# Opening of a two-layer decoder trunk: full-row loads, an early silu table, idle products and re-ordered splits

### What does this kernel compute?

```python
D_MODEL, SEQ, DEPTH, D_FF = 1024, 512, 2, 2816
def swiglu(x, w_gate, w_up, w_down):
    return (jax.nn.silu(x @ w_gate) * (x @ w_up)) @ w_down
...
    for i in range(DEPTH):
        ff1 = swiglu(x, ffn_w_gate[i, 0], ffn_w_up[i, 0], ffn_w_down[i, 0])
        x = layer_norm(ALPHA * x + 0.5 * ff1, ln_g[i, 0], ln_b[i, 0])
        ...   # i == 0: sliding-window attention (rotary on q, k) and spatial gating; i == 1: short convolution
        x = layer_norm(ALPHA * x + mix, ln_g[i, 1], ln_b[i, 1])
        ff2 = swiglu(x, ffn_w_gate[i, 1], ffn_w_up[i, 1], ffn_w_down[i, 1])
        x = layer_norm(ALPHA * x + 0.5 * ff2, ln_g[i, 2], ln_b[i, 2])
        x = x + (p[i] @ ple_w_proj[i]) * jax.nn.sigmoid(x @ ple_w_gate[i])
```

### What was edited?

- x is loaded by one transfer, and slabs 0 and 1 by one each. ScalarE rounds both halves of x, then the four pieces of slab 0, then the two halves of slab 1.
- ScalarE runs a one-column silu before it waits for x, so that the silu table is loaded there.
- kz is cleared first on GpSimd and has a semaphore of its own. TensorE begins with 26 products of kz by itself (128 x 128 by 128 x 194, float32) into a bank that is not in use.
- In tile 1 TensorE waits for the low parts of slab 1 by halves, and not for the whole slab.
- VectorE splits slabs 2 and 3 one behind the other in tile 0 (before: one in tile 0, one in tile 1).
- The rotary work on VectorE lies in six pieces at tiles 7 to 12 (before: four at tiles 6, 8, 10 and 12), and ScalarE makes the tables at tile 13, not 11.

```diff
--- before.py
+++ after.py
@@ -94,7 +94,7 @@
             s, free = n - grown_at, grown_at
         else:
             s, free = slot[n - RAW - GROWN], n - RAW - GROWN + 1
-        load.append(slot.count(s) + (1 if s else 0))
+        load.append(slot.count(s) + 1)
         slot.append(s)
         after.append(free)
     return slot, after, load
@@ -226,12 +226,12 @@
 
         loaded = [sem(f"loaded{s}") for s in range(RAW + GROWN)]
         hi_ready, lo_ready, slab_used = sem("hi_ready"), sem("lo_ready"), sem("slab_used")
-        x_loaded = [sem(f"x_loaded{h}") for h in range(QUADS)]
-        head_loaded = [sem(f"head_loaded{i}") for i in range(HEAD)]
+        x_loaded = sem("x_loaded")
         head_hi, head_lo = sem("head_hi"), sem("head_lo")
 
-        second_loaded, second_hi, second_lo = sem("second_loaded"), sem("second_hi"), sem("second_lo")
+        second_hi, second_lo = sem("second_hi"), sem("second_lo")
         const_loaded, mixer_loaded, out_stored = sem("const_loaded"), sem("mixer_loaded"), sem("out_stored")
+        kz_cleared = sem("kz_cleared")
         setup_ready, angle_ready, table_ready = sem("setup_ready"), sem("angle_ready"), sem("table_ready")
         ident_ready, spatial_ready = sem("ident_ready"), sem("spatial_ready")
         dve_chain = sem("dve_chain")
@@ -327,7 +327,7 @@
             return FIRST_DOWN_BANKS if (layer, half) == (0, 0) else DOWN_BANKS
 
 
-        IDLE_BANK, AFTER_TURN = 6, 14
+        IDLE_BANK, AFTER_TURN, WARM_START = 6, 14, 26
         BEFORE_TURN = {(0, 1): 22, (0, 2): 0, (1, 0): 22, (1, 1): 38, (1, 2): 20}
 
         FIRST_BEFORE_TURN, FIRST_IDLE_BANK = 22, 0
@@ -381,24 +381,9 @@
 
         @block.sync
         def _(sp):
-            def load_x(h):
-                sp.dma_start(x[:, h * PER:(h + 1) * PER, :], xT[:, h * PER:(h + 1) * PER, :]).then_inc(x_loaded[h], 16)
-
-            def load_head(i):
-                c = slice(i * PIECE, (i + 1) * PIECE)
-                sp.dma_start(raw[0][:, c], weights[0][:, c]).then_inc(head_loaded[i], 16)
-
-
-            load_x(0)
-            load_head(0)
-            load_head(1)
-            load_x(1)
-            load_head(2)
-            load_head(3)
-
-            for half, signal in enumerate((second_loaded, loaded[1])):
-                c = slice(half * SLAB // 2, (half + 1) * SLAB // 2)
-                sp.dma_start(raw[1][:, c], weights[1][:, c]).then_inc(signal, 16)
+            sp.dma_start(x[:, :, :], xT).then_inc(x_loaded, 16)
+            for n in range(2):
+                sp.dma_start(raw[SLOT[n]][:, :], weights[n]).then_inc(loaded[SLOT[n]], 16)
             for n in range(2, N_SLABS):
                 if n >= RAW:
 
@@ -427,9 +412,9 @@
 
         @block.gpsimd
         def _(pool):
+            nc.gpsimd.memset(kz[:, :, :], 0.0).then_inc(kz_cleared, 1)
             nc.gpsimd.memset(eps[:, 0:1], LN_EPS).then_inc(setup_ready, 1)
             nc.gpsimd.memset(eps[:, 1:2], LN_EPS / ALPHA ** 2).then_inc(setup_ready, 1)
-            nc.gpsimd.memset(kz[:, :, :], 0.0).then_inc(setup_ready, 1)
             for g in "EM":
                 nc.gpsimd.memset(vz[g][:, :, :], 0.0).then_inc(setup_ready, 1)
             nc.gpsimd.memset(czT[:, :, :], 0.0).then_inc(setup_ready, 1)
@@ -466,17 +451,20 @@
                 nc.scalar.activation(warm_tile[:, warmed[0]:warmed[0] + 1], eps[:, 0:1], func)
                 warmed[0] += 1
 
+            act.wait_ge(setup_ready, 2)
+            warm(ACT.Silu)
+            act.wait_ge(x_loaded, 16)
             for h in range(QUADS):
-                act.wait_ge(x_loaded[h], 16)
                 k = slice(h * PER, (h + 1) * PER)
                 nc.scalar.activation(x_hi[:, k, :], x[:, k, :], ACT.Copy).then_inc(first_hi, 1)
+            act.wait_ge(loaded[0], 16)
+            for h in range(QUADS):
                 for i in (2 * h, 2 * h + 1):
-                    act.wait_ge(head_loaded[i], 16)
                     c = slice(i * PIECE, (i + 1) * PIECE)
                     nc.scalar.activation(w_hi[:, 0, c], raw[0][:, c],
                                          ACT.Copy).then_inc(head_hi if i < HEAD - 1 else hi_ready, 1)
-            for half, (arrived, signal) in enumerate(((second_loaded, second_hi), (loaded[1], hi_ready))):
-                act.wait_ge(arrived, 16)
+            act.wait_ge(loaded[1], 16)
+            for half, signal in enumerate((second_hi, hi_ready)):
                 c = slice(half * SLAB // 2, (half + 1) * SLAB // 2)
                 nc.scalar.activation(w_hi[:, 1, c], raw[1][:, c], ACT.Copy).then_inc(signal, 1)
             done[0] = 2
@@ -484,7 +472,7 @@
             def setup():
                 act.wait_ge(const_loaded, 16 * N_CONST)
 
-                act.wait_ge(setup_ready, 6)
+                act.wait_ge(setup_ready, 5)
                 nc.scalar.activation(ident_r[:, :], ident, ACT.Copy).then_inc(ident_ready, 1)
                 nc.scalar.activation(p_hi[:, :], p_raw[:, :], ACT.Copy).then_inc(p_hi_ready, 1)
 
@@ -506,7 +494,7 @@
                 for f in range(FT):
                     if f == 5:
                         setup()
-                    if f == 11:
+                    if f == 13:
                         rotary_tables()
                     for i, (done_signal, b) in enumerate(zip((gate_done, slab_used), WIDE_BANKS[f % 2])):
                         act.wait_ge(done_signal, f + 1)
@@ -656,6 +644,7 @@
                 act.wait_ge(q_turned, 1)
                 nc.scalar.activation(qT[:, :, :], tiles(QT_BANK, QT, MAIN), ACT.Copy).then_inc(qT_ready, 1)
                 act.wait_ge(k_turned, 1)
+                act.wait_ge(kz_cleared, 1)
                 for head in range(KV):
                     rows = slice(head * HEAD_DIM, (head + 1) * HEAD_DIM)
                     nc.scalar.activation(kz[rows, head, :], bank[KT_BANK][rows, 0:WIN], ACT.Copy).then_inc(kz_ready, 1)
@@ -811,17 +801,28 @@
                     link(nc.vector.tensor_scalar(ang[:, g * ROT_HALF:(g + 1) * ROT_HALF], inv_freq, posf[:, g:g + 1],
                                                  None, ALU.mult))
                 link(nc.vector.tensor_scalar(t, a, 1 / TWO_PI, None, ALU.mult))
+
+            def whole_turns():
+
                 link(nc.vector.tensor_scalar(t, t, MAGIC, None, ALU.add))
                 link(nc.vector.tensor_scalar(t, t, MAGIC, None, ALU.subtract))
                 link(nc.vector.tensor_scalar(hi, t, MAGIC * 4096, None, ALU.add))
                 link(nc.vector.tensor_scalar(hi, hi, MAGIC * 4096, None, ALU.subtract))
 
+            c1, c2, c3 = split_two_pi()
+
+            def reduce_by(parts):
+                for part, c in parts:
+                    link(nc.vector.scalar_tensor_tensor(out=a, in0=part, scalar=-c, in1=a, op0=ALU.mult, op1=ALU.add))
+
+            def coarse_angles():
+
+                link(nc.vector.tensor_tensor(lo, t, hi, ALU.subtract))
+                reduce_by(((hi, c1), (lo, c1)))
+
             def reduced_angles():
 
-                c1, c2, c3 = split_two_pi()
-                link(nc.vector.tensor_tensor(lo, t, hi, ALU.subtract))
-                for part, c in ((hi, c1), (lo, c1), (hi, c2), (lo, c2), (t, c3)):
-                    link(nc.vector.scalar_tensor_tensor(out=a, in0=part, scalar=-c, in1=a, op0=ALU.mult, op1=ALU.add))
+                reduce_by(((hi, c2), (lo, c2), (t, c3)))
 
             def table_angles():
 
@@ -841,7 +842,7 @@
                     dve.wait_ge(wide_hi, f + 1)
                     low(first_o_lo[:, f, :], wide[:, f % 2, 0, :], first_o_hi[:, f, :], wide_lo)
 
-                preparations = (angles, reduced_angles, table_angles, parameter_parts)
+                preparations = (angles, whole_turns, coarse_angles, reduced_angles, table_angles, parameter_parts)
                 for f in range(FT):
                     if f >= 2:
 
@@ -850,10 +851,10 @@
                         dve.wait_ge(wide_copied, 2 * f + i + 1)
                         nc.vector.tensor_tensor(wide[:, f % 2, i, :], bank[b][:, 0:WIN], wide_low[:, f % 2, i, :],
                                                 ALU.add).then_inc(wide_summed, 1)
-                    split_to(f + 2)
-
-                    if f >= 6 and f % 2 == 0 and f // 2 - 3 < len(preparations):
-                        preparations[f // 2 - 3]()
+                    split_to(max(f + 2, 3))
+
+                    if 7 <= f < 7 + len(preparations):
+                        preparations[f - 7]()
                     if f > 0:
                         inner_low(f - 1)
                     dve.wait_ge(wide_summed, 2 * f + 2)
@@ -1378,8 +1379,11 @@
             def first_ffn():
 
 
+                pe.wait_ge(kz_cleared, 1)
+                for _ in range(WARM_START):
+                    nc.tensor.matmul(bank[IDLE_BANK][:, 0:WIN], kz[:, 0, 0:P], kz[:, 1, :], start=True, stop=True)
                 for f in range(FT):
-                    if f > 0:
+                    if f > 1:
                         pe.wait_ge(lo_ready, f + 1)
                     if f >= 2:
 
```

(3 more changed lines are left out.)

### What does the profiler show before the change?

The page is one execution under the profiler, slowest core; times in us unless marked ns, Lnnn a source line. Parts: engine busy times, 40 slices in busy tenths (PEclk is TensorE's granted clock), DMA queues, the critical chain, the costliest instruction groups (busy, mean ns, idle before and its releaser), DMA issues.

```text
span 615.7 us, 7987 instructions; the slowest of 8 cores (609.4 to 615.7 us)
## 1 busy us (share of the span) xinstructions
PE 575.8 (94%) x3137; PEld 426.1 (69%) x3137; DVE 495.6 (80%) x531; ACT 422.9 (69%) x489; POOL 7.0 (1%) x14
## 2 busy tenths in 40 slices
PE   2899999999999989999999899999999989788996
PEld 2899999999988757556656556656575575455663
DVE  3578876765568878889888899889779989899895
ACT  4666656652458766777875877777757579799874
POOL 1001000000000010000000000000000000000000
PEclk9999999999999999999999999999999999799999
DMA  8999999756669554999999999999999999999940
GB/s 215 328 287 307 332 338 330 269 211 220 227 229 327 204 210 153 331 322 329 345 337 342 314 327 344 337 338 340 310 334 343 337 345 330 313 341 340 333 162 17
DMA packets 27974, 180.10 MB, mean 292 GB/s; under 512 B 4893, under 2 KB 5215, under 8 KB 6561
## 3 DMA queue, kind: packets, MB, share of 16 engines
q1 hardware_dynamic: 27937, 179.59, 87.4%
HBM read 179.31 MB, written 0.26 MB: 292 GB/s over the span
## 4 chain that ended last, share of the span: by engine, by line
PE 68%; DVE 19%; ACT 7%; DMA 3%; issue 2%; SPq 1%; DVEq 0%; ACTq 0%
DVE w_lo L780 14%; PE bank L1199 13%; PE bank L1201 13%; PE bank L1200 13%; PE bank L1398 9%; PE bank L1360 5%; ACT w_hi L461 5%; PE bank L1400 4%; PE bank L1467 3%; DMA raw<-weights 3%; PE bank L1362 2%; PE bank L1318 2%; PE bank L1266 1%; PE bank L1263 1%; ACT L466 1%
## 5 line engine op out<-in xcount | busy, mean ns | idle before, releaser
L780 DVE TENSOR_TENSOR w_lo<-raw,w_hi 128x2048 fp32r<-128x2048 f32 x167 | 377.7, 2287 | 38.8 <-ACT w_hi L461 38.0
L461 ACT ACTIVATE w_hi<-raw 128x2048 fp32r<-128x2048 f32 x167 | 314.0, 1908 | 13.7 <-PE bank L1201 9.0
L1398 PE MATMUL bank<-x_parts,w_hi 128*128 128x388 f32 x352 | 106.4, 371 | 13.6 <-DVE w_lo L785 11.5
L1199 PE MATMUL bank<-w_hi,x_parts 128*66 128x512 f32 (+3 forms) x288 | 112.4, 390 | 0.9 <-DVE w_lo L780 0.9
L1201 PE MATMUL bank<-w_hi,x_parts 128*66 128x512 f32 (+3 forms) x288 | 111.7, 388 | 0.0
L1200 PE MATMUL bank<-w_lo,x_parts 128*66 128x512 f32 (+3 forms) x288 | 111.6, 388 | 0.0
L1400 PE MATMUL bank<-x_parts,w_lo 128*128 128x194 f32 x352 | 90.4, 257 | 0.0
L1398 PEld LDWEIGHTS bank<-x_parts,w_hi 128*128 128x128 f32 x352 | 67.8, 193 | 15.2 <-issue 10.9
L1400 PEld LDWEIGHTS bank<-x_parts,w_lo 128*128 128x128 f32 x352 | 68.8, 195 | 0.0
L1199 PEld LDWEIGHTS bank<-w_hi,x_parts 128*66 128x66 f32 (+1 forms) x288 | 40.4, 140 | 25.4 <-DVE w_lo L780 2.1
L1201 PEld LDWEIGHTS bank<-w_hi,x_parts 128*66 128x66 f32 (+1 forms) x288 | 40.0, 139 | 25.2
(11 more groups left out here) (181 smaller groups left out, 557.9 us busy)
## 6 DMA issues: line engine op xcount, KB each, us to landing
raw<-weights SPq DMA_DIRECT2D x167, 1024.0 KB, 16.3
raw<-weights SPq DMA_DIRECT2D x4, 256.0 KB, 8.4
raw<-weights SPq DMA_DIRECT2D x2, 512.0 KB, 10.2
x<-xT SPq DMA_DIRECT2D x2, 388.0 KB, 6.3
sgu_gain<-sgu_gb SPq DMA_DIRECT2D x1, 512.0 KB
spatial_E<-sgu_wT SPq DMA_DIRECT2D x1, 264.0 KB
outT<-x SPq DMA_DIRECT2D x2, 128.0 KB, 2.0
spatial_M<-sgu_wT SPq DMA_DIRECT2D x1, 136.1 KB
```

The costliest lines, as they stand in the source:

```text
L461: nc.scalar.activation(w_hi[:, n % RING, :], raw[SLOT[n]][:, :], ACT.Copy).then_inc(hi_ready, 1)
L780: nc.vector.tensor_tensor(w_lo[SLOT[n]][:, :], raw[SLOT[n]][:, :], w_hi[:, s, :].bitcast(F32), ALU.subtract).then_inc(lo_ready, 1)
L1199: nc.tensor.matmul(out, a_hi, w_hi[:, n % RING, c], start=start, stop=False)
L1398: nc.tensor.matmul(bank[b][:, 0:2 * WIN], w_hi[:, f % RING, c], x_parts[:, k, :, :].rearrange("p s t -> p (s t)"), start=(k == 0), stop=False)
```

### What were the times without the change?

| | |
|---|---|
| median of 3 runs | 640.14 us (615.86, 640.14, 672.59) |
| profiled execution, its own time | 617.51 us |
| its span, slowest core | 615.7 us (cores 609.4 to 615.7) |
| PE busy | 575.8 us (94%) |
| DVE busy | 495.6 us (80%) |
| ACT busy | 422.9 us (69%) |
| read from HBM | 179.31 MB, 292 GB/s over the span |
| chain that ended last | PE 68%, DVE 19%, ACT 7%, DMA 3% |

### Faster or slower?

Change in run time: -0.45%.

The changed kernel takes 613.13 us (median of 5 runs, 612.48 to 613.51). Its ratio to the kernel before is 0.9955, 95% interval 0.9942 to 0.9969: 2.8 us of 616 us, where 5 us had been forecast. Some executions show a lower granted clock on some of their cores and a longer time, as two of the three behind the median of 640.14 us do; ratios and medians from here on leave these out.

A forecast was written before the change was run, and what follows sets the result against it. The prediction took the first 35 us as bound by data; 4.1 us from an earlier fourth slab and about 1 us from the rotary pieces, 5 us in sum, off 615.9 us gave 610.8 us, range 604.5 to 619.

The forecast's parts named there:

- That the data binds the opening: First 35 us: bound by data, TensorE then nearly without a gap, so every microsecond saved there comes off the end.
- Start of the real work near 12.5 us: Opening: 26 idle products end at about 12 or 13 us, then the first real slab runs fast, about 12.5 to 17.2 us.
- the fourth slab 4.1 us earlier, as slabs 1 to 3 come 4 to 5 us earlier: Opening: full-row loads, early table and both splits in a row start the fourth slab near 26.6 us, not 30.7.
- The slow products: TensorE's beginning: 15 or so slow pairs at about 0.5 us instead of 0.29 lose near 3.5 us.
- The rotary pieces and the order of the splits: Six rotary pieces may save about 1 us near 59 us; both splits in a row help the fourth slab's 4.1 us.
- The rival of the prediction: Opening: idle products stay slow, end near 18 us, fourth slab at about 32 us, kernel 617.5 us; no separate chance given.

### Why was the prediction right in direction and wrong in size?

**The main cause.** The change gains 2.8 us (ratio 0.9955), and what carries it is that x and the first two slabs are each loaded by one transfer with full rows. Alone, these loads made the kernel before 0.28% or 1.7 us faster (0.9972, interval 0.9958 to 0.9986); taken back alone, they left the changed kernel no faster than the kernel before (1.0014, 0.9993 to 1.0035). What goes with them in every trace is how the cores are fed: from 5 to 10 us four of the eight cores had 136 to 164 GB/s before and the other four 234 to 255, one of either kind in each pair of neighbours (0 and 1, 2 and 3, 4 and 5, 6 and 7), and after all eight had 250 to 285. The slowest core makes the time, and before it was a starved one. The 26 idle products probably add to that, and only where the data keeps up: without them the changed kernel stood at 0.9969 in place of 0.9955, a difference of 0.9 us whose intervals overlap, with 1.5 us in the trace's opening; alone in the kernel before they gave nothing (1.0008). The early silu table and the wait by halves for slab 1 were never taken out by themselves. Together with the order of the vector work they are all that separates the changed kernel without idle products (0.9969) from the kernel before with the full-row loads (0.9972), which the times cannot tell apart; the down stage begins 0.7 us earlier with them.

**That the data binds the opening: right.** The prediction said that the first 35 us are bound by data and that the rest of the kernel passes a gain on. On the mean core the first product of the down stage moved from 119.0 to 116.0 us, the split of slab 140 from 523.7 to 520.7 us, and the medians of the dies' spans from 612.1 and 611.7 to 609.2 and 608.9 us. Nothing was lost on the way.

**Start of the real work near 12.5 us: right.** It is 12.0 us on the mean core (11.1 to 13.0), against 9.2 us before.

**The step that failed: the fourth slab 4.1 us earlier, as slabs 1 to 3 come 4 to 5 us earlier.** The sum set 26.6 us, from an opening without a gap, against the 30.7 us of core 2. That core was the latest of eight and one of the four starved ones, and which core of a pair is starved differs from trace to trace. There slabs 1, 2 and 3 did land 4.1, 3.9 and 3.7 us earlier, the fourth slab began at 26.0 us, and the down stage began 5.8 us earlier. On the mean core the same slabs landed only 1.8, 1.7 and 1.4 us earlier (slab 0 was whole at 10.2 us, where 9 had been expected) and the fourth began 2.4 us earlier (29.2 to 26.9 us); on core 3, which had waited only 0.3 us behind its first real product, the down stage moved by 0.4 us. After the change core 7 is the latest. Its third slab landed at 18.9 us, TensorE waited 1.4 us for its low part, and the fourth slab began there at 28.7 us. So for the core that makes the time the term was worth 2.1 us and not 4.1, the whole opening 3.1 us (the down stage at 120.9 and then 117.8 us on the latest core), and the kernel gained 2.8 us. The sum took the core that was slowest before as the one that is slowest after.

**The slow products: the size right, the cause half wrong.** Forecast were 3.5 us lost to slow products before; 3.8 us went away (the part of the opening that is neither start nor gap fell from 107.2 to 103.4 us). But the idle products are worth only half of it. Without them in the changed kernel 1.9 us of slow products came back, not 3.8: with unbroken data the products were at full pace 4.7 us after the first real one, in the kernel before, with a waiting TensorE, 8.8 us after it. The Trainium skill, in the page "TensorE: Matmul & The Clock Gate", Part 1, says that the default state is throttled and that activity releases the throttle; the traces agree: the idle products begin at 1.21 us on every core, their records take 691 ns once and then some 530 ns each, and between 4.1 and 7.3 us, by core, they change to 328 ns, as the traces first record the granted clock at its full level of 2.4 GHz.

**The rotary pieces and the order of the splits: over-estimated.** 1 us was forecast for the gap that the rotary work makes near 59 us. It was 0.7 us on five of the eight cores, 0.4 us on the mean, and is gone after; with the old order put back the time could not be told apart from the changed kernel's (0.9959 against 0.9955).

**The rival of the prediction did not occur.** It had the idle products slow throughout, to 18 us. In the trace of the changed kernel their records took some 530 ns each until 4.1 to 7.3 us and 328 ns later, and ended between 11.4 and 13.0 us. On cores 2, 4, 5 and 6 they are nevertheless what the first real product waits for: the first low part of slab 0 was there 0.5 to 0.9 us earlier.

**What stays open.** Why pieces starve one core of each pair, and why one whole transfer is faster than its pieces. The length of the packets alone does not explain it. On core 2 before, packets of 2048 bytes took 262 ns each (7.8 bytes per ns) up to 9 us and 84 ns (24.4) from 9 to 13 us, and those of 4096 bytes 162 ns (25.3) in the first 13 us; those of 8192 bytes took 445 ns (18.4) after. And with whole rows, but x and the first two slabs in eight transfers by groups of partitions, only 2.9 MB had come by 15 us on core 2, against 4.0 MB with three transfers and 3.2 MB with eight short-rowed ones. With those eight transfers all cores were fed alike (225 to 233 GB/s from 5 to 10 us), so whole rows go with the even split; the number or size of the transfers, or the late issue of what follows (slab 2 at 5.1 us against 2.1), has a part in the rate. These were not separated. The Trainium skill, "DMA: Bandwidth & Descriptors", section "Measured (HBM→SBUF, 128 partitions, SWDGE, issued from GpSimd)", advises transfers of at least 1 MiB; these traces, on another path, agree in direction: slabs of 1 MB in one transfer against 256 and 512 KB.

### What carries over to other kernels?

Where the opening of a kernel waits for data, cutting the first loads into pieces to start sooner can be a bad trade: here it started TensorE 3 us sooner and made the kernel 1.7 us slower than three whole transfers. Warming TensorE up was worth something here, if anything, only where data came fast enough to use the pace; in the kernel before it turned slow work into waits. And on a program whose time is that of its slowest core, a sum should be made on the mean core and on the latest core of before and after, not on the gaps of one core.

### What did the runs show of the hardware beyond what was expected?

- TensorE stayed slow for 4.7 us from its first real product with unbroken data, and for 8.8 us when the products came in spurts (means of eight cores).
- A wait in the middle of the opening can cost twice. In the changed kernel with the loads in pieces TensorE waited 2.3 to 2.5 us for the third slab on three cores; within 0.7 us of its end the granted clock fell from 2.4 to 1.2 GHz for 3.4 us, and the products lost some 2 us more. On a fourth core, behind a wait of 2.1 us, it did not fall; in the kernel before with the idle products alone it fell on one core behind a wait of 1.65 us, and not on another behind one of 2.0 us.
- Packets of 2048 bytes moved 7.8 bytes per ns each up to 9 us and 24.4 from 9 to 13 us, on one core of the kernel before; and eight transfers with long packets brought that core no more data by 15 us than eight with short ones.
- Under the loads in pieces one core of each pair (0 and 1, 2 and 3, 4 and 5, 6 and 7) got 120 to 164 GB/s from 5 to 10 us and the other 225 to 255, in all three kernels traced with them: the one before, it with the idle products, and the changed one with its loads in pieces. Which of the two was starved differed from trace to trace (core 0 in the first, core 1 in the other two). With whole rows no core had less than 225.
- At the end of the opening the two groups lay 2.0 us apart in their means in the kernel before and 3.7 us in the changed kernel with the loads in pieces (116.4 to 117.2 and 119.8 to 121.0 us); in the changed kernel all cores lay within 2.7 us (115.1 to 117.8 us), in the kernel before with the full-row loads alone within 3.2 (116.8 to 120.1 us).
